# Moving the head output transposes into each lane's own PSUM bank, and giving the projections a third bank and a third accumulator

## The chip, the cores and the metric

One Trainium2 chip; the same program runs on 8 cores, each with its own share of the work. The metric is device time in microseconds (us) of the slowest core. The engines are named as the profile names them: PE (TensorE), DVE (VectorE), ACT (ScalarE), POOL (GpSimd), SP (the queue that issues most transfers). They run independently and meet only at semaphores.

## The reference

One layer of a hybrid decoder. A combined input projection feeds three groups, whose outputs are concatenated and projected back, then normalised:

```
proj = x @ w_in
conv group:  u = glu_a * sigmoid(glu_b); causal depthwise conv, width 31; LayerNorm; silu; gate
delta group: q,k,v = silu(causal depthwise conv of width 4 of proj);  q,k L2-normalised
             S_t = a_t S_{t-1} + k_t u_t^T,  u_t = beta_t (v_t - a_t S_{t-1}^T k_t),  o_t = S_t^T q_t
             out = o * rsqrt(mean(o*o) + eps) * w * silu(gate)
mem group:   softmax(q K^T) V * silu(gate)
y = layer_norm(alpha * x + concat(groups) @ w_out)
```

The delta rule is computed by chunks: for each tile of 128 tokens a triangular system is inverted, and a state S of 128 x 128 is carried from tile to tile. It is done for a prompt (four sequences) and for 128 short sample sequences.

## The kernel before

The program has two blocks, one after the other. The change is in the first, which ends near 1003 us of the span. It is laid out by hand in **slots**: 20 **periods** (b from -2 to 17) of 24 slots (j). Every engine runs the same double loop over b and j and does in each slot its share of what the tables assign to it; `prev(b, j, d)` means "what PE did d slots ago". Nothing else holds the engines in step but the semaphore waits.

There are 16 units n: units 0 to 7 bring eight heads' state up to this core's tokens, units 8 to 15 are the same heads on its own 1024 tokens, with outputs; number 16 is the sample part. A unit passes three stages:

- **Projection**, in period n-2. `P_MM` spreads 16 x (number of chunks) matmuls evenly over the 24 slots. From unit 8 on there are 12 chunks a period, one every two slots (three column pieces each of keys, values, queries, gate). A chunk is 16 matmuls into one PSUM bank, `psb[ci % 2]`, ci being its number (L715). One slot later ACT scales it into an accumulator (L929, "the tap") and DVE adds two taps of the width-4 convolution out of the bank (L1198); in the next DVE slot it adds the last tap, which counts up `s_cv`. Three slots after the chunk ACT applies silu (L961). Before the first matmul of chunk ci, PE waits for the tap and for `s_cv` of chunk ci-2 (the wait stands ahead of L715). The third chunk of each kind also carries sample columns; their convolution is done six slots later on DVE (L1212, L1215), and ACT's next such chunk waits for it before L924.
- **Preparation of the tiles**, in period n-1, `a_step`: N (norms, L748) in slot 0, D (decays) in 1, T (transposes of keys and values, L783) in 3, G in 6, Aq in 8, Qt in 9, the steps L0 to L5 of the inversion in slots 11 to 16 (L809, L818, L823, L831), W in 18 and X in 20. ACT copies the results of L0 to L4 for the next step (L985, L987).
- **The recurrence**, in periods n and n+1, `hop`: eight tiles, three hops each (r = 0, 1, 2), one hop every two slots. Even units form **lane** 0, odd units lane 1; the two lanes alternate by slot and have a bank each, `psb[2]` and `psb[3]`. r = 0 multiplies keys and queries with the state (L662, L664; columns 0 to 127 and 256 to 383), DVE forms the right side (L1098); r = 1 solves (L677, L678; columns 128 to 255), ACT copies it out (L934) and scales the query product (L942); r = 2 adds to the state and the output (L683, L687), DVE updates the state (L1107) and the output (L1112), and ACT copies the state (L947) for the next r = 0.

Two tiles of a unit from 8 on are a **pair** (`done_pair`, known at the slot s of the second tile's r = 2). ACT squares and sums (L1020, slots after each tile), DVE and POOL form the inverse norm (L1257, L1389, slot s+3), DVE scales (L1264, slot s+4, into `onb`). PE then transposes the pair (L858) and DVE multiplies the result with the norm weight and the gate into `mixT` (L1272). `lanes_later` sets when: PE at the END of slot s+6 for lane 0 and of slot s+7 for lane 1, DVE at the end of the slot after. Both use bank 4, so PE first waits for the L1272 of the pair before. Bank 4 is also the bank of the conv group's gated projections (L733), which end in period 6.

Beside this DVE runs the width-31 convolution as one tap of 1024 columns at a time (L1249, table `C_TAP`, until period 14). Since all queues are in order, a wait holds everything behind it on its engine: a PE chunk that waits for `s_cv` holds the preparation step of its slot and the next hop.

The lines that matter:

```
if ci >= 2:
    f = FROM[ci - 2]
    e.wait_ge(s_tap, ci - 1)
    if f in CONVN:
        e.wait_ge(s_cv, CONVN[f])
```

## Time and profile before

| | us |
|---|---|
| median of 3 runs | 1355.34 |
| the three runs | 1375.55, 1355.34, 1330.32 |
| the profiled execution, its own time | 1329.01 |
| its span (slowest core, core 0) | 1327.5 |
| spans of the 8 cores | 1309.5 to 1327.5 |

| engine | busy us | share of the span |
|---|---|---|
| PE | 1058.8 | 80% |
| DVE | 844.0 | 64% |
| ACT | 598.0 | 45% |
| POOL | 580.8 | 44% |

Busy time is a sum over the whole program; a stage may be held by another engine than the busiest. All times below are from core 0, counted from the start of its span. A period begins on PE with the norm matmuls of L748; for unit 8 (period 7) they start at 483 us, for the sample part (period 15) at 934 us.

### The profile page before, as it was taken

The page shows a single profiled execution, that of the slowest core. Times are in us where ns is not written, and L with a number is a line of the kernel's source. Part 1 is how long each engine was busy: PE and PEld are TensorE (multiplying, and loading weights), DVE is VectorE, ACT ScalarE, POOL GpSimd, SP SyncE. Part 2 cuts the span into 40 slices and gives each one's busy share as a digit, 9 for nine tenths or more (in the row PEclk, how much of TensorE's full clock was granted, in tenths as well). Part 3 has the DMA queues.
Part 4 walks back from the last instruction along what each step waited for, and adds up shares of the span by engine and source line. Part 5 has one row for each costly group of instructions (what it writes and reads, how often), then busy time and mean ns, then how long its engine had stood idle before and what let it go on. Part 6 is the DMA issues. An engine that isn't in the chain of part 4 may idle for free. (4 is left out here: it accounts for less than half of the span.)

```text
span 1327.5 us, 33096 instructions; the slowest of 8 cores (1309.5 to 1327.5 us)
## 1 busy us (share of the span) xinstructions
PE 1058.8 (80%) x11234; PEld 632.6 (48%) x11252; DVE 844.0 (64%) x1593; ACT 598.0 (45%) x1420; POOL 580.8 (44%) x629
## 2 busy tenths in 40 slices
PE   1777998878778788888888899889756877599994
PEld 0445554545454454555555555556543445244442
DVE  0244458788766888767687887765441455457776
ACT  0344555444443443454555555555441555323433
POOL 2032157878788686413144242342311002246753
PEclk9787999989989798999999999899978889699998
DMA  9981131140403322222222222322547658868863
GB/s 141 157 143 18 29 56 18 20 73 17 74 3 55 54 38 35 52 38 35 49 39 40 46 43 52 67 38 50 99 83 120 122 94 162 188 222 239 244 212 115
DMA packets 56067, 112.18 MB, mean 85 GB/s; under 512 B 21072, under 2 KB 35792, under 8 KB 53072
## 3 DMA queue, kind: packets, MB, share of 16 engines
q0 software_dynamic: 23712, 66.79, 30.5%
q1 hardware_dynamic: 32192, 43.28, 11.3%
q8 instruction: 95, 1.56, 0.5%
q14 instruction: 68, 0.56, 0.1%
HBM read 156.38 MB, written 21.07 MB: 134 GB/s over the span
## 5 line engine op out<-in xcount | busy, mean ns | idle before, releaser
L715 PE MATMUL ps<-t 128*128 128x345 bf16 (+3 forms) x2496 | 489.7, 340 | 55.9 <-DMA t<-xp 32.8
L715 PEld LDWEIGHTS ps<-t 128*128 128x128 bf16 x2496 | 232.3, 102 | 198.3 <-issue 62.4
L1198 DVE SCALAR_TENSOR_TENSOR t<-ps,t 128x342 f32<-128x342 f32 (+1 forms) x360 | 204.5, 569 | 101.1 <-ACT t L929 85.5
L1249 DVE SCALAR_TENSOR_TENSOR t<-t 128x1024 f32<-128x1024 f32 x120 | 162.4, 1353 | 4.9
L210 POOL DMA_DIRECT2D t<-w_blk x76 | 45.4, 598 | 236.7 <-PE ps L715 161.3
L1660 PE MATMUL ps<-t 128*128 128x512 bf16 x558 | 130.3, 386 | 5.9 <-DVE t L1845 4.3
L1356 POOL TENSOR_TENSOR t<-t 128x342 bf16<-128x342 bf16 (+1 forms) x72 | 65.4, 908 | 156.5 <-ACT t L961 155.0
L1375 POOL TENSOR_SCALAR t<-t 128x128 f32<-128x128 f32 x120 | 99.3, 828 | 14.2 <-POOL t L1377 11.7
L1178 DVE TENSOR_TENSOR t<-ps,t 128x512 bf16<-128x512 f32 x85 | 58.6, 690 | 71.8 <-PE ps L831 70.5
L929 ACT ACTIVATE t<-ps,t 128x342 f32<-128x342 f32 (+1 forms) x120 | 65.8, 549 | 84.5 <-PE ps L715 83.9
L947 ACT CAST t<-t 128x128 bf16<-128x128 f32 x128 | 38.3, 299 | 138.5 <-DVE t L1107 109.5
L1660 PEld LDWEIGHTS ps<-t 128*128 128x128 bf16 x576 | 54.5, 99 | 70.0 <-issue 8.9
L733 PE MATMUL ps<-t 128*128 128x394 bf16 x384 | 83.4, 338 | 4.0 <-ACT t L1008 2.2
L961 ACT ACTIVATE t<-t 128x342 bf16<-128x342 f32 (+1 forms) x120 | 58.8, 490 | 61.0 <-DVE t L1198 60.6
L1377 POOL TENSOR_TENSOR t<-t 128x128 f32<-128x128 f32 x120 | 75.5, 629 | 17.8
L228 PE MATMUL ps<-t 128*128 128x384 bf16 x384 | 72.4, 346 | 5.4 <-PEq L547 5.4
L662 PE MATMUL ps<-t 128*128 128x128 bf16 x120 | 27.5, 229 | 58.2 <-ACT t L947 57.2
L1080 DVE TENSOR_TENSOR t<-ps,t 128x1024 bf16<-128x1024 bf16 x34 | 41.4, 1217 | 33.6 <-PE ps L784 15.0
L1107 DVE SCALAR_TENSOR_TENSOR t<-t,ps 128x128 f32<-128x128 f32 x120 | 40.3, 340 | 33.5 <-PE ps L687 27.6
L1389 POOL TENSOR_TENSOR t<-t 128x2 f32<-128x2 f32 x32 | 22.4, 701 | 79.6 <-DVE t L1257 79.6
L228 PEld LDWEIGHTS ps<-t 128*128 128x128 bf16 x384 | 39.3, 103 | 37.5 <-issue 16.5
L1339 POOL TENSOR_TENSOR t<-t 64x512 bf16<-64x512 bf16 x34 | 43.4, 1276 | 26.5 <-DVE t L1153 23.7
(254 smaller groups left out, 2026.8 us busy)
## 6 DMA issues: line engine op xcount, KB each, us to landing
t<-w_blk POOLq DMA_DIRECT2D x76, 512.0 KB, 5.3
t<-xres SPq DMA_DIRECT2D x18, 512.0 KB, 5.2
t<-sdelta SPq DMA_DIRECT2D x16, 512.0 KB, 7.1
odelta_s<-t SPq DMA_DIRECT2D x16, 512.0 KB, 4.9
y<-t SPq DMA_DIRECT2D x8, 1024.0 KB, 4.6
t<-w_out POOLq DMA_DIRECT2D x3, 2048.0 KB, 28.0
t<-xo POOLq DMA_DIRECT2D x2, 2364.0 KB, 66.6
t<-ck POOLq DMA_DIRECT2D x4, 1024.0 KB, 9.8
```

Of the source, the lines that this page charges most:

```text
L228: ins = e.matmul(out=psb[bank][:, 0:n], lhsT=wt(w)[:, k, :], rhs=xO[:, k, c0:c0 + n], start=k == 0, stop=k == 15)
L715: ins = e.matmul(out=psb[ci % 2][:, 0:n_], lhsT=wt(w)[:, k, :], rhs=m[:, k, c0:c0 + n_], start=k == 0, stop=k == 15)
L733: ins = e.matmul(out=psb[4][:, 0:w], lhsT=wt(("C", c, x))[:, k, :], rhs=xO[:, k, c0:c0 + w], start=k == 0, stop=k == 15)
L929: e.activation(out=acc[CONVN[c] % 2][:, 0:w], in_=bk[:, 3:3 + w], func=AF.Copy, scale=pv[:, PV_QW + 4 * fc + 3:PV_QW + 4 * fc + 4]).then_i ...
L961: e.activation(out=dst[:, 342 * jj:342 * jj + w], in_=acc[CONVN[c] % 2][:, 0:w], func=AF.Silu).then_inc(s_sil, 1)
L1178: e.tensor_tensor(out=Yn[:].rearrange("p t n -> p (t n)"), in0=psb[7], in1=Yb[(k - 1) % 2][:].rearrange("p t n -> p (t n)"), op=ALU.add).t ...
L1198: ins = e.scalar_tensor_tensor(out=av[:, 0:w], in0=bk[:, q:q + w], scalar=pv[:, PV_QW + 4 * fc + q:PV_QW + 4 * fc + q + 1], in1=av[:, 0:w] ...
L1249: o.inc(e.scalar_tensor_tensor(out=hv, in0=src, scalar=cw, in1=hv, op0=ALU.mult, op1=ALU.add))
L1356: e.tensor_tensor(out=dst[:, a0:a0 + w], in0=q[:, a0:a0 + w], in1=q[:, a0:a0 + w], op=ALU.mult).then_inc(s_sqr, 1)
L1375: o.inc(e.tensor_scalar(out=utap[:], in0=usamp[:, :, q:q + 8], scalar1=cw, scalar2=None, op0=ALU.mult))
L1377: ins = e.tensor_tensor(out=hs, in0=hs, in1=utap[:], op=ALU.add)
L1660: ins = e.matmul(out=psb[OB[u]][:], lhsT=mixT[:, k, 128 * ti:128 * ti + 128], rhs=wo[k // 4][:, k % 4, 512 * nb:512 * nb + 512], start=k = ...
```

## The change

The output transposes of a pair go into columns 128 to 255 of the lane's own bank, at the HEAD of PE's slot s+6 in either lane, ahead of that slot's hop (an r = 2 of the same lane, except after a unit's last pair); DVE's product moves to slot s+7, right behind L1112. PE's r = 0 two slots after the transposes waits for that product (`MX_AT`). Bank 4, free after the conv group, becomes a third bank for the projection chunks from period 7 on (`p_bank`, in the order 4, 0, 1), so that a chunk waits for the one three before it. The accumulators become three. For space, ACT's square writes its unused output into `onb` (it then waits for the transposes of the lane's pair before) in place of a buffer of its own, and `trsS` shares memory with `osb[0]` (the first use of that waits for the three small transfers out of it).

```
-        sqj = [sb(dl2, [128, 128], BF) for _ in range(2)]
-        accs = sb(dl2, [128, 684])
-        acc = [accs[:, 342 * i:342 * i + 342] for i in range(2)]
+        accs = sb(dl2, [128, 1026])
+        acc = [accs[:, 342 * i:342 * i + 342] for i in range(3)]
-        trsS = sb(dl2, [8, 3, 128], BF)
+        trsS = osb[0][0:8, :, :].rearrange("p x n -> p (x n)")[:, 0:192].bitcast(BF).rearrange("p (r n) -> p r n", n=128)
+        N_TWO = CI[9, 0, 0]
+        def p_bank(ci):
+            return ci % 2 if ci < N_TWO else (4, 0, 1)[(ci - N_TWO) % 3]
+        BEFORE = {ci: max([q for q in range(ci) if p_bank(q) == p_bank(ci)], default=None) for ci in FROM}
-        def lanes_later(b, j, d):
-            for lane in (0, 1):
-                n, p = done_pair(*prev(b, j, d + lane))
-                if n is not None and n % 2 == lane:
-                    return n, p
-            return None, None
+        MX_AT = {}
+        for (n, p), q in OSEQ.items():
+            at = (n, 2 * p + 3) if p < 3 else (n + 2, 1)
+            if at[0] <= 15:
+                MX_AT[at] = q
+        def oseq_before(n, p):
+            return OSEQ[n, p - 1] if p else OSEQ[n - 2, 3] if n >= 10 else 0
 tensor engine, head of the slot:
+                        n, p = done_pair(*prev(b, j, 6))
+                        if n is not None:
+                            L = n % 2
+                            e.wait_ge(s_on[L], pair_no(n, p))
+                            if hop(b, j)[0] is not None:
+                                e.wait_ge(s_ub[L], bt_no(*hop(b, j)[:2]))
+                                e.wait_ge(s_ts[L], ot_no(*hop(b, j)[:2]))
+                            else:
+                                e.wait_ge(s_sb[L], bt_no(n, 7))
+                                e.wait_ge(s_os[L], ot_no(n, 7))
+                            bk = psb[2 + L][:, 128:256].bitcast(BF)
+                            for t in range(2):
+                                ins = e.transpose(out=bk[:, 128 * t:128 * t + 128], in_=onb[L][:, t, :], identity=ident_b)
+                            ins.then_inc(s_oT, 1)
 in the hop, r == 0:
+                            if (n, t) in MX_AT:
+                                e.wait_ge(s_mx, MX_AT[n, t])
 at a chunk's first matmul:
-                                if ci >= 2:
-                                    f = FROM[ci - 2]
-                                    e.wait_ge(s_tap, ci - 1)
+                                if ci == N_TWO:
+                                    e.wait_ge(s_glu, 12)
+                                if BEFORE[ci] is not None:
+                                    f = FROM[BEFORE[ci]]
+                                    e.wait_ge(s_tap, BEFORE[ci] + 1)
 end of the slot:
-                        n, p = lanes_later(b, j, 6)
-                        if n is not None:
-                            L = n % 2
-                            e.wait_ge(s_on[L], pair_no(n, p))
-                            if OSEQ[n, p] > 1:
-                                e.wait_ge(s_mx, OSEQ[n, p] - 1)
-                            else:
-                                e.wait_ge(s_glu, 12)
-                            bk = psb[4].bitcast(BF)
-                            ...
 scalar engine:
-                            if CONVN[c] > 2:
-                                e.wait_ge(s_sil, sil(CONV_AT[CONVN[c] - 2]))
+                            if CONVN[c] > 3:
+                                e.wait_ge(s_sil, sil(CONV_AT[CONVN[c] - 3]))
+                            if not L and ot_no(n, t) == 1:
+                                e.wait_ge(s_rows2, 16 * 27)
-                            if ot_no(n, t) > 1:
-                                e.wait_ge(s_so[L], ot_no(n, t) - 1)
-                            e.activation(out=sqj[L][:], ...)
+                            if oseq_before(n, t // 2):
+                                e.wait_ge(s_oT, oseq_before(n, t // 2))
+                            e.activation(out=onb[L][:, t % 2, :], ...)
 vector engine, behind the update of the output in the hop:
+                        n, p = done_pair(*prev(b, j, 7))
+                        if n is not None:
+                            h = n % 8
+                            e.wait_ge(s_oT, OSEQ[n, p])
+                            if p == 0:
+                                e.wait_ge(s_tap, CI[n, 3, 2] + 1)
+                            mx = mixT[:, 4 + h, 256 * p:256 * p + 256]
+                            e.scalar_tensor_tensor(out=mx, in0=psb[2 + n % 2][:, 128:256].bitcast(BF), ...).then_inc(s_mx, 1)
 vector engine, end of the slot: the same product out of psb[4], by lanes_later(b, j, 7), is removed
```

Elsewhere `psb[ci % 2]` becomes `psb[p_bank(ci)]` and `acc[CONVN[c] % 2]` becomes `acc[CONVN[c] % 3]`.

## Rows read from the trace of the kernel before

**Rows 1.** Busy time by stretch: stretch, length, PE, PEld, DVE, ACT, POOL, clock, DMA, GB/s.

```profile
543.00:601.00 58.00, 49.94 (x554) 30.82 (x551) 42.40 (x85) 28.99 (x81) 17.48 (x17) 0.94 0.23 41
601.00:661.00 60.00, 51.27 (x579) 31.74 (x578) 42.25 (x93) 30.64 (x90) 17.20 (x19) 0.94 0.23 40
661.00:717.00 56.00, 47.80 (x567) 29.77 (x564) 43.27 (x96) 31.65 (x96) 19.47 (x20) 1.00 0.24 43
...
771.50:825.50 54.00, 48.57 (x577) 30.20 (x576) 43.79 (x95) 31.53 (x96) 19.11 (x21) 1.00 0.25 44
825.50:884.00 58.50, 51.38 (x571) 31.35 (x568) 43.86 (x95) 31.44 (x94) 18.39 (x21) 0.94 0.31 58
884.00:934.00 50.00, 47.02 (x580) 30.00 (x579) 25.36 (x54) 25.49 (x70) 17.57 (x16) 1.00 0.26 45
```

**Rows 2.** Waits of PE, 483 to 934 us: us in total, times, longest.

```profile
PE ps L715 <- DVE t L1198: 16.8, 20, 1.3
PE ps L818 <- ACT t L987: 14.4, 7, 3.8
PE ps L662 <- ACT t L947: 13.2, 17, 1.9
```

**Rows 3.** Timeline of PE in period 10: start, us, [idle before <- releaser].

```profile
675.28 1.34 PE L715 MATMUL ps<-t 128*128 128x345 bf16 x8 [1.04 <-DVE t L1198]
...
684.39 1.76 PE L715 MATMUL ps<-t 128*128 128x471 bf16 x8 [1.26 <-DVE t L1198]
...
691.06 0.44 PE L818 MATMUL ps<-t 64*64 64x64 bf16 x16 [1.17 <-ACT t L987]
```

**Rows 4.** Busy time in slots 4 to 11 of period 10, columns as in Rows 1.

```profile
668.85:688.36 19.51, 14.97 (x138) 8.97 (x135) 18.57 (x35) 8.72 (x27) 8.17 (x8) 1.00 0.16 28
```

**Rows 5.** Timeline of ACT behind that stretch.

```profile
688.18 0.24 ACT L924 COPY t<-t 128x48 f32<-128x48 f32 x1 [2.13 <-DVE t L1215]
...
690.29 0.62 ACT L987 CAST t<-ps 128x512 bf16<-128x512 f32 x1
```

**Rows 6.** Waits of DVE in 561 to 573, 616 to 631 and 845 to 851 us.

```profile
DVE t L1198 <- ACT t L929: 0.5, 1, 0.5
...
DVE t L1153 <- PE ps L789: 1.1, 1, 1.1
...
DVE t L1166 <- PE ps L794: 1.6, 1, 1.6
DVE t L1198 <- ACT t L929: 0.8, 1, 0.8
```

**Rows 7.** A wait of PE in period 8, then three stretches of PE with their clock, columns as in Rows 1.

```profile
574.87 0.55 PE L818 MATMUL ps<-t 64*64 64x64 bf16 x13 [2.44 <-ACT t L987]
...
615.70:619.10 3.40, 3.40 (x20) 2.29 (x19) 2.19 (x6) 1.27 (x6) 0.75 (x1) 0.51 0.46 94
...
574.70:578.20 3.50, 3.33 (x56) 2.47 (x57) 1.50 (x4) 1.40 (x5) 0.27 (x1) 0.51 0.19 37
...
691.00:694.40 3.40, 3.34 (x108) 2.65 (x108) 2.22 (x3) 2.43 (x9) 0.00 (x0) 1.00 0.56 112
```

**Rows 8.** Timelines of DVE, ACT and PE around slot 17 to 19 of period 10.

```profile
703.56 1.26 DVE L1215 SCALAR_TENSOR_TENSOR t<-t 128x128 f32<-128x128 f32 x3
704.74 0.48 DVE L1272 SCALAR_TENSOR_TENSOR t<-ps,t 128x256 bf16<-128x256 bf16 x1
...
705.02 0.24 ACT L924 COPY t<-t 128x48 f32<-128x48 f32 x1 [2.83 <-DVE t L1215]
...
706.46 0.22 PE L662 MATMUL ps<-t 128*128 128x128 bf16 x1 [0.55 <-ACT t L947]
```

**Rows 9.** Timeline of the last tiles of unit 15.

```profile
990.08 0.37 PE L858 MATMUL ps<-t 128*128 128x128 bf16 x2
...
991.06 0.47 DVE L1272 SCALAR_TENSOR_TENSOR t<-ps,t 128x256 bf16<-128x256 bf16 x1
991.38 0.27 PE L662 MATMUL ps<-t 128*128 128x128 bf16 x1 [0.93 <-DVE t L1112]
```

More of the change, by code:

```diff
@@ L706, in _ @@
                                     if c[1] % 2 == 0:
-                                        ins = e.matmul(out=psb[ci % 2][:, 0:256], lhsT=wt(w)[:, k, :], rhs=mT[:, k, :], start=k == 0, stop=k == 15)
+                                        ins = e.matmul(out=psb[p_bank(ci)][:, 0:256], lhsT=wt(w)[:, k, :], rhs=mT[:, k, :], start=k == 0, stop=k == 15)
                                         continue
@@ L710, in _ @@
                                         mc, kk = q // 16, q % 16
-                                        ins = e.matmul(out=psb[ci % 2][:, 128 * mc:128 * mc + 128], lhsT=mT[:, kk, 128 * mc:128 * mc + 128], rhs=wt(w)[:, kk, :], start=kk == 0, stop=kk == 15)
+                                        ins = e.matmul(out=psb[p_bank(ci)][:, 128 * mc:128 * mc + 128], lhsT=mT[:, kk, 128 * mc:128 * mc + 128], rhs=wt(w)[:, kk, :], start=kk == 0, stop=kk == 15)
                             else:
@@ L714, in _ @@
                                 for k in range(k0, k1 + 1):
-                                    ins = e.matmul(out=psb[ci % 2][:, 0:n_], lhsT=wt(w)[:, k, :], rhs=m[:, k, c0:c0 + n_], start=k == 0, stop=k == 15)
+                                    ins = e.matmul(out=psb[p_bank(ci)][:, 0:n_], lhsT=wt(w)[:, k, :], rhs=m[:, k, c0:c0 + n_], start=k == 0, stop=k == 15)
                             if k1 == 15:
@@ L846, in _ @@
                             ins.then_inc(s_aPE, 1)
-                        n, p = lanes_later(b, j, 6)
-                        if n is not None:
-                            L = n % 2
-                            e.wait_ge(s_on[L], pair_no(n, p))
-                            if OSEQ[n, p] > 1:
-                                e.wait_ge(s_mx, OSEQ[n, p] - 1)
-                            else:
-                                e.wait_ge(s_glu, 12)
-                            bk = psb[4].bitcast(BF)
-                            for t in range(2):
-                                ins = e.transpose(out=bk[:, 128 * t:128 * t + 128], in_=onb[L][:, t, :], identity=ident_b)
-                            ins.then_inc(s_oT, 1)
             @block.scalar
@@ L889, in decays @@
                         if f == 1:
-                            ins = e.copy(out=trsS[:], in_=v3(by.bitcast(BF)[0:8, 384:768]))
+                            ins = e.copy(out=trsS, in_=v3(by.bitcast(BF)[0:8, 384:768]))
                         ins.then_inc(s_trs, 1)
@@ L1262, in _ @@
                             if q > 1:
-                                e.wait_ge(s_oT, OSEQ[n, p] - 2)
+                                e.wait_ge(s_oT, oseq_before(n, p))
                             e.tensor_tensor(out=onb[L][:], in0=osb[L][:], in1=ms[L][:, 0:2].unsqueeze(2).broadcast_to([128, 2, 128]), op=ALU.mult).then_inc(s_on[L], 1)
-                        n, p = lanes_later(b, j, 7)
-                        if n is not None:
-                            h = n % 8
-                            e.wait_ge(s_oT, OSEQ[n, p])
-                            if p == 0:
-                                e.wait_ge(s_tap, CI[n, 3, 2] + 1)
-                            mx = mixT[:, 4 + h, 256 * p:256 * p + 256]
-                            e.scalar_tensor_tensor(out=mx, in0=psb[4].bitcast(BF)[:, 0:256], scalar=pv[:, PV_NW:PV_NW + 1], in1=mx, op0=ALU.mult, op1=ALU.mult).then_inc(s_mx, 1)
             @block.gpsimd
```

11 lines of the change are left out of this document (6 added, 5 removed).

## The prediction

> **What bounds the kernel now.** I read four views in this order. The busy time by period [rows 1] shows that from period 8 to 13 neither engine is full: PE is busy 47.8 to 51.4 us of 54 to 60, DVE 42 to 44. They hold each other up. The waits of PE between 483 and 934 us, all that the third bank can touch, say on what [rows 2]: 16.8 us, in 20 cases, is the wait that the change loosens (a chunk for the last tap of the chunk two before), 14.4 us is the inversion step L1 and its successors waiting for ACT's copy, 13.2 us the r = 0 hop waiting for ACT's copy of the state. So the most that can go directly is 16.8 us, 1.3% of the time. The timeline says where in a period the 20 cases lie: in period 10, PE idles 1.04 us before the chunk at 675.28 and 1.26 us before the one at 684.39, in slots 6 and 10, and periods 11 and 12 repeat the pattern; a few smaller ones lie beside them [rows 3]. The reader should then look at what DVE does in those slots: from 668.85, when the keys' transposes release it, to 688.36 it is busy 18.57 of 19.51 us [rows 4]. In slots 4 to 11 **DVE is the bound**, with the taps, the width-31 convolution and the products of the preparation; PE waits there because DVE is late, and PE ahead of it has nothing to gain. The stretch ends with DVE's sample convolution (L1215), ACT sits idle 2.13 us for it and only then reaches, in order, the copy that L1 needs, at 690.29 [rows 5]. PE has finished its chunk by then and waits 1.17 us [rows 3]. Behind L1, in slots 12 to 24 and 0 to 3, PE, ACT and DVE hand over to each other and the late-tap wait is almost absent.
>
> **Part 1, the third bank.** It takes the wait before L715 away in each of the 20 cases, since the chunk three before is two slots older. In periods 10, 11 and 12 the gain is zero: DVE's stretch has the same work, ACT's copy comes at the same time, and PE's idle time moves from slots 6 and 10 (1.04 + 1.26 us) into the wait for L818 (1.17 us becomes some 2.4 us) and into the waits for the state copy. What covers it is DVE's stretch; if DVE were faster, up to 2.3 us a period would show. It is different where DVE's stretch has holes that a late PE made: 0.5 us in period 8, 1.1 us in period 9 and 1.6 + 0.8 us in period 13 [rows 6]. The sum is 4.0 us; each hole stands behind a PE wait of this kind of about its size (the longest is 1.3, so of period 13's 2.4 us I take 1.9). I take **-3.5 us**. Bounds: 0 (PE is held by the hops anyway) and -16.8 us (every wait recovered) [rows 2]. I am near the low end because the row of the DVE stretch is the nearest to the question.
>
> The Trainium skill, page "Perfetto Trace Analysis", section "Matmuls", says that independent matmul groups should rotate through different PSUM banks so that the evacuation of one overlaps the next. By that rule alone the gain would be the whole row, 16.8 us; that is a rival below.
>
> **Part 2, the transposes and the product.** Nothing is added to either engine: 32 pairs, two transposes each, and 32 products of 0.48 us [rows 8] stay. PE's wait for the pair before in bank 4 goes. What changes is order.
> (a) In slot 17 the product of lane 0 stood behind the sample convolution (703.56 to 704.82, then the product at 704.74) [rows 8]; now it stands ahead of it. ACT is idle 2.83 us waiting for just this convolution, and behind ACT PE idles 0.55 us before r = 0 at 706.46 [rows 8]. So the product's 0.48 us, less the 0.1 to 0.2 us that DVE has free there, goes onto the path: +0.3 us in each of six periods, 8 to 13, **+1.8 us** (bounds 0, if PE's later steps cover it, and 6 x 0.48 = 2.9). In slot 5 the product moves too, but inside DVE's full stretch, where order costs nothing.
> (b) r = 0 of every second tile now waits for the product as well as for the state copy. Both follow L1107; the copy is there about 0.4 us before the product ends, since L1112 stands between. Where the hop is not late this is hidden. In the bare recurrence at the end it is not: the hop at 991.38 would wait for the product, which ends at 991.53 [rows 9], plus the 0.15 us of a hand-over: +0.3. With the pair before it and the transposes that now stand ahead of r = 2 twice (0.2 us each at the low clock, where they ran after it at 990.08 [rows 9]) it is **+0.8 us** (bounds 0 and 1.5). The cover elsewhere is that PE comes to the hop later than the product; without it the cost would be 0.3 us for up to 28 tiles, 8 us.
> (c) The transposes wait for the scaled pair one to two slots earlier than before. L1264 stands in DVE's slot s+4, PE's hop of slot s+5 needs DVE's slot s+4 anyway; in the trace the two lie over 2 us apart, so nothing.
> (d) The square's wait for earlier transposes, the third accumulator, the shared `trsS` and the order of SP's small transfers: each waits for something at least a slot, and mostly a period, old. POOL and SP get no new work. 0.
>
> The skill's page "PSUM — Partial Sum Buffer", section "PSUM bank collisions raise a hardware error", says that two engines must not touch one bank at once, whatever the columns. It speaks against this part: it is why r = 0, which writes other columns, has to wait for the product; the price is (b).
>
> **Part 3, the clock.** The granted clock fell to half in stretches of 3.4 us, for instance from 574.70, after PE had waited 2.44 us for L818, and from 615.70, after two waits for DVE and ACT; behind the 1.17 us wait at 691.06 it stayed at full [rows 7]. Periods 8, 9 and 13 have two such stretches each and last 58, 60 and 58.5 us, those without 54 to 56 us [rows 1]: about 2 us a stretch. The change shortens the waits in slots 6 and 10 (three stretches could go, -6 us) and lengthens those before L818 in periods 10 to 12 (three could come, +6 us). I take 0 and keep both ends.
>
> **Sum:** -3.5 + 1.8 + 0.8 = -0.9 us on the profiled execution's 1329.0 (span 1327.5 and 1.5 around it): **1328 us**. That execution lies 2.0% under the median of the runs shown, 1355.3, and beside their lowest, 1330.3.
>
> **The rivals.**
> *A: the waits are recovered in full.* For it: PE is the busiest engine, and 20 waits on one line look like a plain shortage of banks. Against it: DVE's full stretch [rows 4], and ACT's copy that comes when DVE lets it [rows 5]. Time: 1329.0 - 16.8 + 2.6 = 1315 us; with the three clock stretches of Part 3 gone too, 1309.
> *B: slower, by the inversion step.* Place: slot 12 of periods 10, 11, 12. PE's idle time gathers in one wait before L818; from a length at which the clock falls, which it did after 2.44 us and not after 1.17, the next 3.4 us run at half clock, and that is where PE, not DVE, sets the pace (PE 3.34 of 3.40 us busy at full clock [rows 7]). Price: 3 x 2 us, and a longer stretch in periods 8, 9 and 13, where one is there now, up to another 3 x 1.7. With no gain from Part 1 and its +2.6: 1329.0 + 2.6 + 6 = 1338 us, at most 1343. It decides once two of these six stretches appear.
> *C: the change acts nowhere*, since each hop needs DVE's slot before it and so holds PE as the tap did. Then only Part 2 is left: 1329.0 + 2.6 = 1332 us. For it: the r = 0 waits of 13.2 us [rows 2]. Against: DVE's holes in periods 8, 9, 13.
>
> **How the numbers follow.** Forecast, net within 3 us of the profiled time, 0.50; B 0.20; A 0.15; C 0.10; 0.05 for what I don't see. About 2%, 27 us, is what a measurement of this kernel can tell from no change. No case comes near it: the best is 20 us faster, the worst 14 us slower. So faster by over 2% 0.04, within 0.91, slower by over 2% 0.05. The cases reach from 1309 to 1343. The time shown after will be a median of a few executions, and two of the three shown before lie 26 and 46 us above the profiled one with the same program; so the upper end takes in the median's 26 us on the forecast, 1355. Range 1311 to 1355; the likeliest case's own range is 1323 to 1333 in an execution like the profiled one.
>
> **What would show it.** Right: the wait of L715 for L1198 nearly gone between period 7 and 14; the waits of L818 for L987 up by 1 us or more a period, and those of L662 up; DVE's stretch of slots 4 to 11 as long as now (19.5 us) in period 10, its holes in 8, 9 and 13 smaller; ACT's wait for L1215 in slot 18 0.3 us longer; a new wait of L662 for the product at the end. Wrong: periods 10 to 12 shorter by 2 us each (A), half-clock stretches behind L818 there (B), or the wait for L1198 replaced one for one by waits of the hops in the same slots, with DVE's holes unchanged (C).

## The result, and the profile after

| | kernel before | kernel after |
|---|---|---|
| median, us | 1330.3 | 1335.74 |
| lowest and highest run | 1327.99, 1375.55 | 1334.38, 1338.02 |
| profiled execution, its own time | 1329.01 | 1335.79 |
| its span | 1327.5 | 1334.3 |

The ratio is 1.0043, 95% interval 1.0028 to 1.0057: the changed kernel is **5.7 us slower** (3.7 to 7.6). That lies within 2% and within the range, but on the other side of zero from the forecast of -0.9 us. The median of 1355.34 shown at first holds runs in which the cores of a die ran at a lower clock; both medians above are of six runs each, and every ratio below leaves such runs out.

The code moved by some lines: the chunk is now L741 (was L715), the late tap L1221 (L1198), the inversion step L1 is L844 (L818), its copy by ACT L1002 (L987), r = 0 is L686 and L688 (L662, L664), the transposes of a pair L674 (L858), the product with norm weight and gate L1135 (L1272), the sample convolution L1238 (L1215), the copy behind it L937 (L924). Fences show the slowest core of each run (core 6 for after, core 0 for before) unless another is named. The busy time of the engines in after, and the busy time by period (stretch, length, PE, PEld, DVE, ACT, POOL, clock, DMA, GB/s), to be held against [rows 1]:

```profile
PE 1064.8 (80%) x11234; PEld 634.3 (48%) x11252; DVE 845.6 (63%) x1593; ACT 598.8 (45%) x1420; POOL 580.3 (43%) x629
...
546.30:604.80 58.50, 48.78 (x558) 30.26 (x556) 42.88 (x86) 29.06 (x81) 17.47 (x18) 0.97 0.23 40
604.80:665.50 60.70, 52.70 (x571) 32.05 (x569) 41.99 (x92) 30.52 (x90) 17.22 (x20) 0.92 0.23 40
665.50:722.40 56.90, 48.33 (x574) 30.17 (x571) 43.88 (x97) 32.18 (x97) 19.24 (x21) 1.00 0.24 43
722.40:778.60 56.20, 50.02 (x573) 30.77 (x571) 44.55 (x95) 31.73 (x95) 19.19 (x20) 0.97 0.24 43
778.60:834.20 55.60, 49.81 (x571) 30.49 (x570) 43.62 (x95) 31.61 (x95) 18.82 (x20) 0.97 0.24 42
834.20:889.60 55.40, 48.91 (x572) 30.10 (x570) 43.74 (x95) 31.75 (x96) 18.44 (x22) 1.00 0.33 62
889.60:941.20 51.60, 48.66 (x569) 30.38 (x567) 25.36 (x54) 24.99 (x67) 17.37 (x15) 0.97 0.25 44
```

On these two cores period 13 got 3 us shorter (58.5 to 55.4) and its clock full; periods 12 and 14 lost 1.6 us each, with a clock of 0.97 in place of 1.00. One core is a thin base, so I took the start of every period on all eight cores and the median of the lengths, and counted, over the eight cores, the stretches in which the granted clock stood at half, in units of 3.4 us (a piece of 6.8 us counts as two):

```
period                         7    8    9    10   11   12   13   14   sum
before   median length, us    59.0 58.5 58.5 57.0 54.3 53.9 57.2 50.4
         half-clock stretches    9   14    9    4    0    0    6    4    46
after    median length, us    58.9 59.2 58.0 56.9 56.2 55.7 55.4 51.7
         half-clock stretches   12   16   11    1    8    8    0    8    64
```

From the start of period 7 to the end of the first block the median core takes 4.4 us more. Periods 11 and 12 lose 1.9 and 1.8 us, 14 loses 1.3, period 13 wins 1.8. In 11, 12 and 14 all eight cores now have a half-clock stretch, where none, none and four had one. What one costs can be read within before, where some cores have it in a period and others don't: period 10 takes 57.7 to 57.8 us with it and 56.4 without, period 14 51.1 to 51.2 and 49.6, so 1.3 to 1.5 us.

Over periods 8 to 14 the mean core is 3.8 us longer in after (389.6 to 393.4). PE's idle time in them is 47.5 us before and 47.9 after; its busy time goes from 342.1 to 345.6, and the time at half clock from 15.8 to 22.2 us. The work is the same, and 6.4 us more at half the clock are 3.2 us of it, by an estimate at half the rate. So in the traces PE does not wait longer than before; its waits lie elsewhere, and it works more slowly behind them.

The waits of PE in the same eight periods of after (us in total, times, longest) stand against [rows 2]:

```profile
PE ps L844 <- ACT t L1002: 19.4, 7, 4.1
PE ps L686 <- ACT t L962: 12.6, 12, 1.8
PE ps L686 <- DVE t L1135: 7.8, 10, 2.0
```

The chunk's wait for the late tap, 16.8 us before, is gone from the list. In its place L1 waits 5 us more for ACT, and the r = 0 hop waits 7.8 us for the product. That row is new, but it is not all new time: a wait is put down to what ended it, and r = 0 waited for ACT's state copy before (13.2 us). Why eight cores lose their clock in period 11 is in the timeline of PE there (start, us, [idle before <- releaser]) and in two windows (columns as above):

```profile
734.70 0.22 PE L686 MATMUL ps<-t 128*128 128x128 bf16 x1 [0.50 <-DVE t L1135]
...
747.77 1.34 PE L741 MATMUL ps<-t 128*128 128x345 bf16 x8
...
751.96 0.44 PE L844 MATMUL ps<-t 64*64 64x64 bf16 x16 [2.85 <-ACT t L1002]
...
753.25 2.51 PE L741 MATMUL ps<-t 128*128 128x345 bf16 x8
...
731.30:749.10 17.80, 15.94 (x141) 9.30 (x139) 16.96 (x35) 9.00 (x26) 8.55 (x8) 1.00 0.21 35
752.50:755.90 3.40, 3.40 (x43) 1.95 (x39) 2.15 (x6) 1.37 (x4) 0.71 (x1) 0.50 0.02 5
```

DVE is still full in slots 4 to 11 (16.96 of 17.80 us). PE now runs ahead of it and then stands idle in one piece, 2.85 us, before L1; after it the clock is 0.50 and PE, busy 3.40 of 3.40 us, needs 2.51 us for the chunk that took 1.34 at full clock. The same wait before L1 in period 10 of before was 1.17 us of idle time and cost no clock [rows 3, 7].

In period 12 the stretch is not behind L1. PE waits 1.83 us for L1 there and the clock stays full; it falls in slot 19, behind the 1.83 us that r = 0 waits for ACT's state copy, which stands in ACT's queue behind the copy that waits for the sample convolution. Seven of the eight cores show this order, one has its stretch behind L1:

```profile
806.71 0.44 PE L844 MATMUL ps<-t 64*64 64x64 bf16 x16 [1.83 <-ACT t L1002]
...
821.88 0.24 ACT L937 COPY t<-t 128x48 f32<-128x48 f32 x1 [3.04 <-DVE t L1238]
...
823.43 0.22 PE L686 MATMUL ps<-t 128*128 128x128 bf16 x1 [1.83 <-ACT t L962]
...
824.20:827.60 3.40, 3.40 (x12) 1.44 (x11) 2.29 (x5) 2.89 (x9) 0.92 (x2) 0.50 0.17 41
```

That wait of r = 0 was 0.83 us before and is 1.19 with two banks (run e1 below). Period 14 has its stretch behind another wait, that of the pair's transposes for ACT:

```profile
902.53 0.28 PE L674 MATMUL ps<-t 128*128 128x128 bf16 x2 [2.50 <-ACT t L957]
903.02 2.77 PE L741 MATMUL ps<-t 128*128 128x384 bf16 x8
...
902.70:906.10 3.40, 3.35 (x15) 1.78 (x14) 3.40 (x9) 0.51 (x2) 1.15 (x1) 0.50 0.00 0
```

This idle time is not new. In before r = 2 waits 2.62 us at the same place on all eight cores, and four of them lose the clock behind it; core 0 does not:

```profile
897.00 0.22 PE L683 MATMUL ps<-t 128*128 128x128 bf16 x1 [2.62 <-ACT t L942]
```

### The profile page after: what moved, and what is told of

It is laid out like the page before. It is cut to its first block and busy times, and to the rows that moved or that the text cites. A ratio compares the mean times of both kernels' runs of the same rounds, so it can differ in the third digit from the quotient of the medians.

```text
span 1334.3 us, 33156 instructions; the slowest of 8 cores (1321.5 to 1334.3 us)
## 1 busy us (share of the span) xinstructions
PE 1064.8 (80%) x11234; PEld 634.3 (48%) x11252; DVE 845.6 (63%) x1593; ACT 598.8 (45%) x1420; POOL 580.3 (43%) x629
## 5 line engine op out<-in xcount | busy, mean ns | idle before, releaser
L741 PE MATMUL ps<-t 128*128 128x345 bf16 (+3 forms) x2496 | 489.2, 339 | 41.3 <-DMA t<-xp 33.0
L741 PEld LDWEIGHTS ps<-t 128*128 128x128 bf16 x2496 | 232.1, 102 | 182.3 <-issue 50.4
L1221 DVE SCALAR_TENSOR_TENSOR t<-ps,t 128x342 f32<-128x342 f32 (+1 forms) x360 | 204.5, 569 | 100.8 <-ACT t L942 85.1
L1272 DVE SCALAR_TENSOR_TENSOR t<-t 128x1024 f32<-128x1024 f32 x120 | 164.1, 1367 | 4.9
L686 PE MATMUL ps<-t 128*128 128x128 bf16 x120 | 27.6, 230 | 65.2 <-ACT t L962 51.7
L228 PE MATMUL ps<-t 128*128 128x384 bf16 x384 | 75.4, 356 | 5.2 <-PEq L555 5.2
```

Of the source, the lines that this page charges most:

```text
L228: ins = e.matmul(out=psb[bank][:, 0:n], lhsT=wt(w)[:, k, :], rhs=xO[:, k, c0:c0 + n], start=k == 0, stop=k == 15)
L741: ins = e.matmul(out=psb[p_bank(ci)][:, 0:n_], lhsT=wt(w)[:, k, :], rhs=m[:, k, c0:c0 + n_], start=k == 0, stop=k == 15)
L1221: ins = e.scalar_tensor_tensor(out=av[:, 0:w], in0=bk[:, q:q + w], scalar=pv[:, PV_QW + 4 * fc + q:PV_QW + 4 * fc + q + 1], in1=av[:, 0:w] ...
L1272: o.inc(e.scalar_tensor_tensor(out=hv, in0=src, scalar=cw, in1=hv, op0=ALU.mult, op1=ALU.add))
```

## The experiments

Ratios are to the kernel before, with their 95% interval; 0.1% is 1.3 us. Where two ratios are compared, their intervals together leave some 0.25%, 3.4 us, open. Period lengths are medians over the eight cores as above, half-clock stretches are counted over the eight.

### Which part costs: the new order with two banks, and with the old bank

```
e1_two_banks (after):      return ci % 2        # p_bank; the third accumulator stays
e6_order_only (before):    the new slots, order and accumulators; the transposes stay in bank 4,
                           r = 0 doesn't wait for the product
```

> The changed kernel with the projections in banks 0 and 1 throughout: the transposes, the product and its wait as changed, bank 4 unused. Clock theory (the third bank itself costs time: PE runs ahead, its idle time gathers in one wait before L1 of periods 10 to 12 and the clock falls behind it): period 11 back from 56.2 to 54.6 us or less, no half-clock stretch behind L1 in periods 10 to 12, waits of a chunk for the last tap back at 15 to 18 us, time 2 to 4 us below the changed kernel, 1332 to 1334. Order theory (the product ahead of the sample convolution and the new wait of r = 0 cost everything): periods 11 and 12 stay at 56.2 and 55.7 us, time 1335 to 1338. If the third bank brought the 3.5 us that I forecast, this kernel is slower than the changed one, 1338 to 1340.

Measured: 1337.86 us, **1.0072** (1.0051 to 1.0094). Without the third bank the rest of the change costs 9.6 us (6.8 to 12.5), where my sum had 2.6. The difference to after, 0.29%, is 3.9 us (some 0 to 7), with intervals that overlap a little; the traces of the first block show 1.2 us of it. Its waits of PE from 483 to 934 us:

```profile
PE ps L741 <- DVE t L1221: 17.8, 18, 1.4
PE ps L844 <- ACT t L1002: 14.9, 7, 4.1
PE ps L686 <- ACT t L962: 8.1, 10, 1.6
PE ps L686 <- DVE t L1135: 6.4, 6, 2.0
```

The late-tap wait is back at its old size, L1's wait back to 14.9, and with it the clock of periods 11 and 12: two stretches each, 54.8 and 54.4 us (after: eight each, 56.2 and 55.7). Periods 9, 10 and 13 are 2.3, 1.3 and 1.2 us longer than in after, period 8 is 1.4 shorter. So the third bank gives in 9, 10 and 13 and takes in 8, 11 and 12. In period 11 L1 starts 29.7 us into the period here and 29.6 in after: what after loses there it loses behind L1. The row of r = 0's wait for the product, 6.4 us, stays: it belongs to Part 2. With the row for the state copy it makes 14.5 us, where r = 0 waited 13.2 before.

> The kernel before with only the order changed: transposes at the head of slot s+6, product right behind the output's update, both still in bank 4 with the wait for the pair before, no wait of r = 0 for the product, two banks. My term (a), the product ahead of the sample convolution: +1.8 us over before, 1332, with ACT's wait for that convolution up by some 2 to 4 us in all. Against it, if the new wait of r = 0 is what costs: same as before within 1 us (1330), and the distance to the kernel with two banks and the wait is 3 us or more. My term (b) had that distance at 0.8 us.

Measured: 1348.84 us, 1.0156 (1.0116 to 1.0196), slower than all the others, and **inconclusive** for what it was made for. With both lanes in bank 4, PE's transposes at their new, earlier place wait for the product of the other lane:

```profile
PE ps L678 <- DVE t L1137: 19.0, 9, 3.9
```

That is a stall of its own, and it says nothing on the order in DVE's slot 17. It does say that this order costs more with both lanes in bank 4 than with a bank for each (e1).

### Is it the clock behind L1: fill the wait, or put a wait back

```
e4_filled_wait (after), before L1 in units 11 to 13:
+    for _ in range(24): e.matmul(out=psb[p_bank(cur)][:, 472:512], lhsT=ident_b, rhs=ident_b[:, 0:40], ...)
e9_large_fill (after), same place:
+    for _ in range(8): e.matmul(out=psb[7][:, 0:512], lhsT=ident_b, rhs=xO[:, 0, 30:542], ...)
e5_bank_with_wait (after), before a chunk, from period 10:
+    if c[0] >= 12 and ci - 2 > BEFORE[ci]:
+        f = FROM[ci - 2]; e.wait_ge(s_tap, ci - 1)     # and s_cv likewise
```

> The changed kernel with 24 extra small matmuls (40 columns each, into unused columns of the current chunk's bank) ahead of PE's wait for L1 in the periods of units 11 to 13. They add about 1.3 us of PE work inside a wait of 2.8 us. Clock theory: no half-clock stretch behind L1 in periods 10 to 12, period 11 at 54.7 us or less instead of 56.2, time 1.5 to 3 us below the changed kernel. Order theory: the wait only gets shorter, period 11 stays at 56.2, time unchanged or up to 1 us more.

Measured: 1.0040 (1.0022 to 1.0058), period 11 at 56.2 us, eight stretches in each of periods 11 and 12, as without the fill. The fill took only 0.6 us of the wait of 2.85 us; in period 11 PE still idles 2.2 us before L1 (L848), and the next chunk runs at half clock:

```profile
741.61 0.76 PE L843 MATMUL ps<-t 128*128 128x40 bf16 x24
744.55 0.44 PE L848 MATMUL ps<-t 64*64 64x64 bf16 x16 [2.19 <-ACT t L1006]
...
745.69 2.51 PE L741 MATMUL ps<-t 128*128 128x345 bf16 x8
```

So the run doesn't test what it was for; a larger fill had to.

> The changed kernel with 8 extra matmuls of 512 columns into bank 7 ahead of PE's wait for L1 in the periods of units 11 to 13, 1.7 us of full-size work (the 24 small ones of the run before left the half-clock stretches where they were). Clock theory: no half-clock stretch behind L1 in period 11, period 11 at 54.7 us instead of 56.2. Period 12, whose stretch lies behind the hop of slot 19, keeps it. Time 1 to 2.5 us below the changed kernel. If the clock is not what lengthens period 11: 56.2 us still, even where the stretch is gone.

Measured: stretches in periods 11 and 12 from 8 and 8 to **0 and 3**, period 11 from 56.2 to 54.7 us, period 12 from 55.7 to 54.0. A timeline of PE in its period 11 (core 2), in which the fill (L842) takes the place of idle time before L1 (L847):

```profile
745.82 1.68 PE L842 MATMUL ps<-t 128*128 128x512 bf16 x7
748.62 0.44 PE L847 MATMUL ps<-t 64*64 64x64 bf16 x16 [1.12 <-ACT t L1005]
```

In period 11 L1 comes no earlier by it, 29.6 us into the period in both runs; what changed is that PE idles 1.12 us before it, not 2.85, and the period is 1.5 us shorter. That shows for period 11 the step "idle in one piece, then half clock, then a longer period". Period 12 was forecast to keep its stretch, since it stands at slot 19 and the fill in slot 12. Five of eight cores lost it all the same, though r = 0's wait there is as long as before (1.92 us), and the period is 1.7 us shorter; why the fill reaches so far stays open. The total does not follow: 1.0054 (1.0032 to 1.0076) against 1.0043. Period 13 got 0.7 us longer and has seven stretches where there were none; the rest is not resolved. The forecast of 1 to 2.5 us in the total was missed.

The Trainium skill, "TensorE: Matmul & The Clock Gate", section "Part 1: The HAM clock gate", says that a gate passes half the clock's pulses or all of them by how busy PE has been recently. The granted clock of after agrees: in its stretches it is 0.50 or 1.00, and nothing between.

> The changed kernel with its three banks, but from the chunks of period 10 on PE also waits, as before, for the last tap of the chunk two before. A wait is added and nothing is taken away. Clock theory: PE's idle time is spread again, no half-clock stretch behind L1 in periods 10 to 12, period 11 at 54.6 us, and the kernel is 1.5 to 4 us faster than the changed one. If instead the third bank helps or is neutral: 0 to 3 us slower than the changed one, periods 11 and 12 at 56 us or more.

Measured: 1.0064 (1.0044 to 1.0084). Periods 11 and 12 come to 54.9 and 54.3 us, with 0 and 2 stretches: there an *added* wait makes a period shorter by 1.3 us. Periods 10 and 13 pay for it (58.2 and 57.9 us, after 56.9 and 55.4), and the sum is no better. So the same wait is harmful in some periods and protective in others.

### What eats the lead: DVE's sample convolution earlier

The chain in front of L1 is: DVE's stretch, L1238 at its end, ACT's L937 waiting for it, and L1's copy behind that in ACT's queue [rows 5]. In before ACT waits 33.6 us for that convolution between 483 and 934 us. In after (the timeline in slot 18 of period 10, then the sum over 486 to 941 us) it is:

```profile
710.39 0.24 ACT L937 COPY t<-t 128x48 f32<-128x48 f32 x1 [3.15 <-DVE t L1238]
...
ACT t L937 <- DVE t L1238: 37.4, 14, 4.8
```

```
e3_before_conv_early (before), and in e10:
-    for c in P_END.get(prev(b, j, 6), []):
+    for c in P_END.get(prev(b, j, 4), []):
e12_conv_three_slots (before): prev(b, j, 3)
e7_no_repeated_waits (after), r = 2:
-    e.wait_ge(s_ub[L], bt_no(n, t))
+    if not waited: e.wait_ge(s_ub[L], bt_no(n, t))
e10_both (after): e7 and e3 together
e11_both_two_banks: e10 with return ci % 2
```

> The kernel before with DVE's sample convolution two slots earlier (slots 9, 15, 21 instead of 11, 17, 23), nothing else changed. ACT's wait for it was 33.6 us in total and stands ahead of the copies for L1 and of the state copy in slot 18. If that wait holds the path as I read it, ACT's wait falls below 12 us, PE's wait for L1 in periods 10 to 12 by 0.5 us or more each, and the kernel is 3 to 8 us faster than before. If DVE's full stretch holds it whatever the order: within 1.5 us of before.

Measured: 1318.34 us, **0.9919** (0.9902 to 0.9936), 11 us under the kernel before. Its waits, of PE and then of ACT (core 3), 483 to 934 us:

```profile
PE ps L715 <- DVE t L1198: 17.2, 21, 1.3
PE ps L662 <- ACT t L947: 13.9, 12, 3.1
PE ps L818 <- ACT t L987: 7.8, 7, 1.5
...
ACT t L924 <- PE ps L715: 11.2, 11, 1.9
```

ACT's copy no longer waits for the convolution at all, L1's wait falls from 14.4 to 7.8 us, and the stretches from 46 to 37, of which periods 11 to 13 have none. The late-tap wait is untouched at 17.2 us: with 16.8 us on that line, the wait worth removing was another, on another engine. The forecast was 3 to 8 us.

> The kernel before with the sample convolution three slots earlier instead of two (slots 8, 14, 20). If two slots already took it out of ACT's way (ACT's wait for it is gone in that run's trace), nothing more is to be had: within 2 us of that run, 0.990 to 0.994 of before. If DVE's order inside its full stretch still matters, because what the convolution pushes back is then nearer to PE's chunk, it is 2 to 5 us slower than with two slots.

Measured: 1346.74 us, 1.0135 (1.0104 to 1.0165). One slot further and the gain is turned over, 18 us above before and 28 above e3, where 2 to 5 were forecast:

```profile
PE ps L715 <- DVE t L1198: 31.7, 22, 3.9
```

That row was 17.2 us in e3. The one edit puts the convolution a slot nearer to the late taps that PE's chunks wait for; which instruction pushes which was not followed. In DVE's full stretch order is not free, though I had written that it costs nothing.

> The changed kernel without the two waits that the r = 2 hop repeats right after the transposes have made them (the solution's copy and the scaled query product, both already waited for at the head of the slot). Nothing else changes. Wait theory (each wait that PE executes costs it 0.11 us of its sequencer where it does not run ahead; the trace shows 0.23 us from the second transpose to the hop's matmul where the matmuls behind follow at 0.055): 0.2 us at each of 32 pairs, period 14 from 51.7 to 51.3 us or less, the time 2 to 6 us below the changed kernel. If a satisfied wait is free: no change within 0.5 us.

Measured: 1.0037 (1.0023 to 1.0051). Taking the two repeated waits away brings the hop's matmul nearer to the second transpose, from 0.17 us to 0.06 (start to start, median over the pairs of all cores). Period 14 gets shorter (51.7 to 51.1 us); the total, 0.8 us lower, is unresolved against 1.0043, and the forecast of 2 to 6 us was missed.

> The changed kernel without the repeated waits and with the sample convolution two slots earlier. If the product ahead of the sample convolution was what cost in slot 17 (my term (a), some 1.8 us), that cost is gone here, and the gain over the kernel without repeated waits is larger by 1 to 2 us than the one that the earlier convolution brings the kernel before. In all 5 to 12 us below the changed kernel, which would put it below the kernel before too. If term (a) was not real, the two gains are equal.

Measured: 1320.27 us, **0.9923** (0.9906 to 0.9939): the changed kernel with the early convolution also beats both kernels, and is no better than e3. The early convolution gains 10.8 us on the kernel before and 15.2 on e7 (1.0037 to 0.9923), 4.4 us more, where term (a) alone called for 1 to 2; most of the rest is the third bank, as the next run shows. On the far side of the early convolution the change neither costs nor gives anything that the ratios resolve.

> The kernel of the run before (transposes in the lanes' banks, no repeated waits, sample convolution two slots earlier), with the projections in banks 0 and 1 only. It prices the third bank where ACT is no longer held in slot 12, so that PE's lead is not eaten by the wait for L1. Third bank worth its bubbles (the 17 us of waits for the last tap are then mostly real): 4 to 10 us slower than with three banks, periods 8 to 13 longer by 0.5 to 2 us each. DVE's full stretch is the bound all the same: within 2.5 us of it.

Measured: 1326.83 us, 0.9982 (0.9964 to 1.0). Now the two parts can be read again, with ACT not held. The **third bank** is worth 0.9982 - 0.9923 = 0.59%, 7.8 us (the traces of the first block: 512.1 to 505.0 us), where it was worth 3.9 with ACT held. By period (8 to 14) it gives, against two banks, +0.8, -2.4, -1.7, -0.6, -2.1, -1.4, -1.4 us; with ACT held it was +1.4, -2.3, -1.3, +1.4, +1.3, -1.2, 0. **Part 2** costs 0.9982 - 0.9919 = 0.63%, 8.4 us (e11 and e3 differ in it, and in e7's edit, alone). Here are its waits of PE and a piece of slots 5 and 6 of its period 12 (core 2), first the waits:

```profile
PE ps L743 <- DVE t L1223: 16.3, 17, 1.3
PE ps L687 <- ACT t L964: 8.0, 7, 2.8
PE ps L687 <- DVE t L1137: 5.9, 6, 2.0
...
778.83 0.47 DVE L1137 SCALAR_TENSOR_TENSOR t<-ps,t 128x256 bf16<-128x256 bf16 x1
779.22 1.22 DVE L1097 TENSOR_TENSOR t<-ps,t 128x1024 bf16<-128x1024 bf16 x1
780.35 0.57 DVE L1223 SCALAR_TENSOR_TENSOR t<-ps,t 128x342 f32<-128x342 f32 x1
...
779.45 0.22 PE L687 MATMUL ps<-t 128*128 128x128 bf16 x1 [0.49 <-DVE t L1137]
...
781.06 1.38 PE L743 MATMUL ps<-t 128*128 128x345 bf16 x8 [1.33 <-DVE t L1223]
...
783.30 2.49 PE L743 MATMUL ps<-t 128*128 128x345 bf16 x8
...
783.30:785.80 2.50, 2.50 (x11) 1.13 (x9) 2.33 (x3) 0.00 (x0) 0.60 (x1) 0.53 0.29 57
```

The product (L1137, 0.47 us) stands at the head of DVE's slot. The hop waits 0.49 us for it, the late tap behind it comes later and the chunk waits 1.33 us for that, and the next chunk runs at half clock, 2.49 us instead of 1.34. Five of the eight cores have this stretch in period 12.

### What of Part 2 costs: leave the product out

```
f1_own_bank_no_product (e11): - if (n, t) in MX_AT: e.wait_ge(s_mx, MX_AT[n, t])
                              - the 32 products L1137
f2_bank4_no_product (e3):     - e.wait_ge(s_mx, OSEQ[n, p] - 1)   # ahead of the transposes
                              - the 32 products L1272
```

Both leave the product of the delta heads' output with norm weight and gate out.

> The kernel with the early sample convolution, the transposes in the lanes' banks and two projection banks, and WITHOUT DVE's product of the transposed output with weight and gate (32 instructions left out; the deltanet part of the mixed result keeps only its gate), so that r = 0 has no wait for it. To be read against the next kernel, which leaves the same product out with the transposes in bank 4 at the end of the slot. With the product in, the two were 0.63% apart (0.9982 and 0.9919 of before), some 8 us. Theory 'the new wait of r = 0 for the product is what the change costs': the two come together to 2 us or less, 0.15%. Theory 'the transposes at the head of the slot and their waits cost it': they stay 5 us or more apart. My forecast had the wait at 0.8 us and the rest at 1.8 us.

> The kernel before with the early sample convolution and WITHOUT the same product (32 instructions left out), so that PE's transposes in bank 4 don't wait for it either. Its own gain over the kernel with the product is DVE's 15 us of work less what is hidden: 2 to 6 us below 0.9919 of before if DVE's full stretch holds the periods, less than 1 us if DVE's products lie in its idle time.

Measured: f1 1317.66 us, 0.9923 (0.9904 to 0.9941); f2 1317.65 us, 0.9921 (0.9903 to 0.994). The same piece of period 12 in f1 (core 7), and r = 0's wait in it from 483 to 934 us:

```profile
781.98 1.34 PE L741 MATMUL ps<-t 128*128 128x345 bf16 x8 [1.05 <-DVE t L1219]
783.72 1.34 PE L741 MATMUL ps<-t 128*128 128x345 bf16 x8
...
PE ps L685 <- ACT t L962: 13.6, 12, 2.8
```

Without the product the chunk waits 1.05 us and the clock stays. Three things follow. f1 and f2 are 0.02% apart, so without the product the transposes' place, bank and order cost **nothing** that can be measured (within some 3.4 us; the traces of periods 8 to 14 differ by 0.2). From e11 to f1 0.59%, 7.8 us, go: the product at the head of the slot, with r = 0's wait for it, is nearly the whole of Part 2's 8.4 us. By period (8 to 14) it is +0.8, +0.2, +1.1, +0.2, +1.7, +1.2, +1.0 us, 6 us, and it arises at slots 6 and 7 in periods 10, 12, 13 and 14, at slot 13 in period 8. And from e3 to f2 nothing goes (0.9919 and 0.9921), as forecast for products in DVE's idle time: at their old place at the end of the slot all 32 cost nothing that the ratios resolve (the traces show 1.0 us).

How the 7.8 us come about is not what the wait rows suggest. R = 0 waits 8.0 + 5.9 = 13.9 us in e11 and 13.6 in f1, where it waits for the state copy alone. Over periods 8 to 14 the mean core of e11 is 5.3 us longer: PE idles 1.3 us more, is busy 4.0 us more with the same work, and stands 8.1 us longer at half clock. Period 12 shows both shares: in e11 it takes 53.6 to 53.8 us on the three cores at full clock, 54.4 to 55.3 on the other five, and in f1 52.7 on all eight. So the price is partly later work and partly the clock behind it. What stays open is how it divides between the wait of r = 0 and the pushing back of the keys' product and the late tap behind it; an experiment that moves the product behind the tap and keeps the wait would tell, and was not run.

## Why the prediction was wrong, step by step

**Sum.** Forecast -0.9 us, measured +5.7. The terms, as the prediction put them:

| term | forecast, us | what the runs show, us |
|---|---|---|
| Part 1, third bank | -3.5 (0 to -16.8) | -3.9 (after against e1; about 0 to -7) |
| Part 2, all | +2.6 | +9.6 (e1), +8.4 (e11 against e3, both with the early convolution) |
| of it (a), slot 17 | +1.8 | 1.2 as the difference of 9.6 and 8.4, not resolved |
| of it (b), r = 0's wait for the product | +0.8 | +7.8 (e11 against f1), with what stands behind the product on DVE |
| of it (c), (d) | 0 | 0, within 3.4 us (f1 against f2) |
| Part 3, clock | 0 | +18 stretches over eight cores, at 1.3 to 1.5 us each some 3 us a core (an estimate from the rows above), contained in the terms above |

**Two steps failed: the price of (b), and Part 3's zero for the clock.** I costed r = 0's wait at nothing outside the bare recurrence because "PE comes to the hop later than the product", and put +0.8 us; the product at its new place with that wait costs 7.8 us (e11 against f1). In the periods the hop does come early enough to wait: 10 times, 7.8 us in all, between 486 and 941 us of after. I had looked at the tail, where the timeline showed both instructions, and took the periods for hidden without placing the product beside the hop in one of them. But the sum of r = 0's waits hardly grows by it (13.6 to 13.9 us). What I left out is what a later hop and a later tap set off: short waits of PE near each other in slots 5 to 7, and behind them, on some or all cores, a stretch at half clock. Part 3 looked for new stretches only before L818 in periods 10 to 12, priced none behind the waits of Part 2, and took the two ends as equal. They were not: 64 stretches against 46, and PE's idle time as long as before.

That the price comes near the 8 us that I had named for the uncovered wait is luck: that figure was 0.3 us of waiting for each of 28 tiles, and in the traces the cost is about 1 us in each of five periods.

**(a), slot 17.** The step itself shows: ACT's wait before the copy went from 2.83 to 3.15 us [rows 8], as forecast 0.3, and with two banks (e1) r = 0 of slot 18 waits 0.36 us longer than before in periods 12 and 13 and 0.71 in 11. With the third bank on top it waits 1.84 us in period 12, and there the clock falls. But beside it I wrote that in slot 5 the product's place costs nothing since the stretch is full anyway. That sentence belongs to the same error: e11 against f1 shows a cost at just that place, and e12 shows how far order inside the full stretch can reach (+18 us). That DVE is full tells how long its own work takes; which instruction of PE waits is decided by the order.

**The tail.** Its new wait came at the place forecast: r = 0 starts 0.15 us behind the product's end. Its size is not resolved. From the start of period 15 to the second block the median core takes 67.0 us before and 67.3 after (forecast 0.8 more), and the cores of one run lie between 63 and 70. The timeline of DVE and PE there, against [rows 9]:

```profile
996.45 0.47 DVE L1135 SCALAR_TENSOR_TENSOR t<-ps,t 128x256 bf16<-128x256 bf16 x1
997.07 0.27 PE L686 MATMUL ps<-t 128*128 128x128 bf16 x1 [1.46 <-DVE t L1135]
```

**Part 1.** The size holds within what can be resolved (-3.5 forecast, -3.9 measured), but that is in part luck, since the places are wrong in four of the six periods 8 to 13. Forecast: gain in 8, 9 and 13, nothing in 10 to 12. Measured against e1: gain in 9, 10 and 13, loss of 1.4 and 1.3 us in 11 and 12, and of 1.4 in 8. "DVE's stretch is the cover" was half of it: the lead was lost, and the idle piece that it became cost the clock on top. e10 against e11 shows the bank worth 7.8 us once the convolution is out of the way, gains in 11 and 12 included; what ate the lead there was ACT's wait behind L1238, which the prediction had as the end of DVE's stretch and not as a thing that could be moved. On the median core PE's lead over e1 grows to 2.5 us by slot 10 of period 11, is 0 behind L1's wait in slot 12, and one slot later PE is 1.45 us behind.

**Part 3.** I named both ends (three stretches could go, three could come) and took zero. Both happened, and did not cancel: six fewer in period 13 and three fewer in period 10 over the cores, against eight more each in 11 and 12, four in 14, and seven in 7 to 9. The wait in front of L1 in 11 was 2.85 us, near the 2.4 that Part 1 forecast, and [rows 7] had a stretch behind 2.44 us; for period 11 the two together already spoke for the loss. In period 12 the stretch came elsewhere, behind r = 0 in slot 19. The 2 us a stretch that I read from periods of unlike work on one core are 1.3 to 1.5 where the cores of one period are compared.

**The rivals.** B had the number nearest to the result (1338 us), and its mechanism is shown by e9 for period 11. In 10 it didn't occur (one core of eight), in 12 the stretch stands in another slot. But it isn't the cause of most of the loss: with two banks, and periods 11 and 12 at nearly full clock, the kernel is slower still (e1). B also had Part 2 at 2.6 us and Part 1 at nothing, where 9.6 less 3.9 make the 5.7 us. A (1315 us) fell: the late-tap waits went, and PE idled as long as before, 5 us more of it at L1 and 7.2 at r = 0 (12.6 + 7.8 against 13.2). C fell, since the bank does give 3.9 and, with the convolution early, 7.8 us; the 1332 us it named was nearer to the result than the forecast, for the reason that it had no gain in it.

**The rules on banks.** The kernel keeps to the rule of the Trainium skill, page "PSUM — Partial Sum Buffer", section "PSUM bank collisions raise a hardware error", that two engines must not touch one bank at once. No run here breaks it, so none shows what would come of that. R = 0's wait for the product was put in for it, and with the product's new place it costs 7.8 us, not 0.8. The rotation of banks, which as rival A would have given the whole row of 16.8 us, gave 3.9.

**A faster kernel.** Two versions beat both kernels by the same margin: before with the convolution two slots earlier (one number edited, 1318.3 us), and after with the same edit (1320.3 us). The first is the simpler. By e3, e11 and f1, a kernel with the early convolution and three banks, and the product at the end of its slot, would be the next to try; it was not run. Whether it would gain is open, since as the kernel is written r = 0 waits for the product as long as it is read from the lane's bank.

## What to carry to other kernels

Where a change makes a hop wait for one more thing, find the two instructions side by side in the trace of an ordinary period, not only where the wait is easiest to see, and follow what stands behind the moved instruction on its own engine: here products of 0.47 us at the head of a slot, with a hop waiting for them, cost 7.8 us in all, and at the end of it, with no hop waiting, nothing that could be measured. Don't read the cost off the new row of waits: compare the idle time as a whole, and the busy time and the clock beside it. When PE is held by another engine's queue, a lead from more banks can be only idle time in a larger piece, and the clock can make that worse than the small waits it replaced; first free the in-order wait that holds the queue (here one copy of ACT, 11 us), then buy banks. Attribute with pairs of runs that differ in one thing and in both settings of the other: the third bank was worth 3.9 or 7.8 us, depending on it.

## What the runs showed of the hardware

- Behind 2.85 us of idle PE before L1 in period 11 the granted clock was 0.50 on all eight cores (after), behind 2.2 us too (e4), and behind 1.12 us it stayed full on all eight (e9).
- The length of one idle piece doesn't decide it. 1.84 us before r = 0 in slot 18 was followed by half clock in period 12 of after on seven cores, in period 13 on none; 2.62 us before r = 2 in period 14 of before, the same on all eight cores, on four; and in e11 0.49 and 1.33 us shortly after each other on five of eight.
- A stretch at half clock of 3.4 us makes a period 1.3 to 1.5 us longer in before, and in period 13 of e11 nothing (55.3 us with and without).
- Two satisfied semaphore waits between two groups of PE's matmuls put them 0.11 us further apart (0.17 us against 0.06, after and e7).
- The second block, which no edit touches, took 322.7 us on the median core of before and 324.2 to 325.3 us on those of after and e1. Single profiles therefore don't carry a difference of 2 us in the total, and the ratios over several runs were used for it.
